# A decoder trunk on eight cores: gates by a hyperbolic tangent, and work moved between three engines

### What is the reference?

```python
def rg_lru(u, h0, w_a, b_a, w_x, b_x, lam):
    ...
    r = jax.nn.sigmoid(jnp.einsum('btnk,nkj->btnj', ub, w_a).reshape(bsz, t, c) + b_a)
    i = jax.nn.sigmoid(jnp.einsum('btnk,nkj->btnj', ub, w_x).reshape(bsz, t, c) + b_x)
    log_a = -LRU_C * r.astype(jnp.float32) * jax.nn.softplus(-lam.astype(jnp.float32))
    a = jnp.exp(log_a)
    mult = jnp.sqrt(-jnp.expm1(2.0 * log_a))
    b = mult * (i * u).astype(jnp.float32)
    ...
    _, h = lax.associative_scan(combine, (a, b), axis=1)

def layer(x, mk, mv, buf_a, buf_b, h0, lw):
    ...
    xn = rms_norm(x, g[0])
    proj = xn @ w_in
    ...
    hb, hc, hh, u, gc, gr = jnp.split(proj, cuts, axis=-1)
    ya, new_a = causal_dwconv(hc * hh, buf_a, conv_a_w)       # width 3
    y_conv = (hb * ya) @ w_conv_out
    uc, new_b = causal_dwconv(u, buf_b, conv_b_w)             # width 4
    uc = uc + conv_b_b
    hseq, h_last = rg_lru(uc, h0, w_gate_a, b_gate_a, w_gate_x, b_gate_x, lru_lambda)
    y_rnn = hseq @ w_rnn_out
    z = jax.nn.sigmoid(gc) * y_conv + jax.nn.sigmoid(gr) * y_rnn
    x = x + rms_norm(z @ w_mix_out, g[1])
    ...
```

### What was edited?

- A sigmoid was three ScalarE functions (Exp, Ln, Exp). It becomes one Tanh of half the argument; "plus one" is put into the VectorE multiplications that use it, and the halves go into constants, into the exponents of `a` and `a2`, into the root (-0.25, 0.25) and into the reading of the mixer's output.
- `sqrt(1 - a2)` was Ln and Exp for each item. It becomes one Sqrt over the two `a2` buffers of two neighbouring items.
- The casts of the convolved input (`ucb`) and of the scan's result (`hsb`) to bf16 go to GpSimd, from VectorE and ScalarE.
- The first tap over G (`ya2`) goes from VectorE to ScalarE, where it stands in front of the previous item's gates. VectorE's second half of the item becomes a step of its own, `ya`.
- The scan comes one item later, and from the seventh item on `scan` and `iu` stand behind the projection step. More buffers hold `a`, `ti` and `uc`.
- Two accumulation banks of norms are kept out of the banks that the gate products use.

```diff
@@ -342,21 +342,32 @@
         s = [("pass", l, p)]
         items = [(t, c) for cp in range(4) for t in early for c in (2 * cp, 2 * cp + 1)]
         n = len(items)
-        for i in range(n + 3):
+        for i in range(n + 4):
             if i < TWO_G:
                 s.append(("halo", items[i][0], l, items[i][1]))
             if TWO_G <= i + 1 < n:
                 s.append(("halo", items[i + 1][0], l, items[i + 1][1]))
+            scans = []
+            if 3 <= i < n + 3:
+                scans.append(("scan", items[i - 3][0], l, items[i - 3][1]))
             if 2 <= i < n + 2:
-                s.append(("scan", *items[i - 2][:1], l, items[i - 2][1]))
+                scans.append(("iu", items[i - 2][0], l, items[i - 2][1]))
+            if i < TWO_G:
+                s += scans
             if i < n:
                 s.append(("proj", items[i][0], l, items[i][1]))
+            if i >= TWO_G:
+                s += scans
             if i == n:
                 s += [("gg", a, l, 0), ("gg", a, l, 1)]
+            if i < n:
+                s.append(("ya", items[i][0], l, items[i][1]))
             if 1 <= i < n + 1:
                 s.append(("gate", items[i - 1][0], l, items[i - 1][1]))
-            if i >= 3:
-                s.append(("hsb", items[i - 3][0], l, items[i - 3][1]))
+            if i >= 2 and i % 2 == 0 and i < n + 1:
+                s.append(("root", items[i - 2][0], l, items[i - 2][1]))
+            if i >= 4:
+                s.append(("hsb", items[i - 4][0], l, items[i - 4][1]))
             if i < n:
                 s.append(("keep", items[i][0], l, items[i][1]))
             s += self.take_left((14, 14, 20, 24)[i] if i < 4 else 7)
...
@@ -534,26 +545,21 @@
             elif k == "gate":
                 e = step[1:]
                 i = self.P.at[("item",) + e]
-                for name, bk, end in (("ga", banks[6], "er"), ("gx", banks[7], "ei")):
+                for name, bk, end in (("ga", banks[6], "r"), ("gx", banks[7], "i")):
                     if bk in P.pinned:
                         P.rotate((name,) + e, "bank", banks[:6], [("act_did", end) + e])
                     else:
                         P.take((name,) + e, [bk], [("act_did", end) + e])
-                P.take(("tr",) + e, [M[0]], [("act_did", "a2e") + e])
-                P.take(("ti",) + e, [M[1]], [("dve_did", "iu1") + e])
-                P.take(("a",) + e, [M[2 + i % 2]], [("dve_did", "hs") + e])
+                P.take(("ti",) + e, [M[i % 2]], [("dve_did", "iu1") + e])
+                P.take(("a",) + e, [M[(2, 3, 6, 7)[i % 4]]], [("pool_did", "hsb") + e, ("pool_did", "carH") + e])
                 P.take(("a2",) + e, [M[4 + i % 2]], [("dve_did", "iu") + e])
...
                 self.pe_group(("yc", t, l, c), W_CO + c // 2, c % 2, t, l, self.R(t))
             elif k == "yr":
                 _, t, l, c = step
-                pe.wait_ge("act_did", "hsb", t, l, NCH - 1)
+                pe.wait_ge("pool_did", "hsb", t, l, NCH - 1)
                 self.pe_group(("yr", t, l, c), W_RO + c // 2, c % 2, t, l, self.R(t)[:, 8:16])
...
@@ -870,7 +877,7 @@
     def pe_gate(self, t, l, c):
         pe = self.pe
         T = self.size(t)[0]
-        pe.wait_ge("dve_did", "ucb", t, l, c)
+        pe.wait_ge("pool_did", "ucb", t, l, c)
...
@@ -1021,15 +1028,24 @@
                 self.act_proj(*step[1:])
             elif k == "gate":
                 self.act_gate(*step[1:])
-            elif k == "hsb":
+            elif k == "ya":
+                _, t, l, c = step
+                T, nseq, L = self.size(t)
+                act.wait_ge("dve_did", "G", t, l, c)
+                self.wait_free(act, "ya", t, l, c)
+                self.act_do(a.activation(out=self.slot("ya", t, l, c)[:, 0:T].rearrange("p (s t) -> p s t", s=nseq),
+                                         in_=self.G3(t, l, c)[:, :, 2:2 + L], func=AF.Copy,
+                                         scale=self.vcol("caw", 3 * l + 2, c)), "ya2", t, l, c)
+            elif k == "root":
                 _, t, l, c = step
                 T = self.size(t)[0]
-                act.wait_ge("dve_did", "hs", t, l, c)
-                self.wait_free(act, "hsb", t, l, c)
-                self.act_do(a.copy(out=self.R(t)[:, 8 + c, 0:T], in_=self.slot("hs", t, l, c)[:, 0:T]), "hsb", t, l, c)
+                act.wait_ge("act_did", "a2e", t, l, c + 1)
+                a2 = self.m[:, 4:6, 0:T]
+                self.act_do(a.activation(out=a2, in_=a2, func=AF.Sqrt, scale=-0.25, bias=self.cst[:, 2:3]), "a2", t, l, c)
+                self.C.mark("act_did", "a2", t, l, c + 1)
...
-                self.act_sigm(("gc",) + step[1:], "tgc", 0.0)
-                self.act_sigm(("gr",) + step[1:], "tgr", 0.0)
+                self.act_tanh("gc", "gc", "tgc", 0.0, *step[1:])
+                self.act_tanh("gr", "gr", "tgr", 0.0, *step[1:])
...
-    def act_sigm(self, key, place, bias):
+    def act_tanh(self, key, bank, place, bias, *e):
 
         act = self.act
...
-        act.wait_ge("pe_did", {"r": "ga", "i": "gx"}.get(key[0], key[0]), *e)
+        T = self.size(e[0])[0]
+        act.wait_ge("pe_did", bank, *e)
         self.wait_free(act, place, *e)
-        self.act_do(a.activation(out=dst, in_=bk, func=AF.Exp, scale=-1.0, bias=bias), "e" + key[0], *e)
-        act.wait_ge("act_did", "e" + key[0], *e)
-        self.act_do(a.activation(out=dst, in_=dst, func=AF.Ln, bias=self.cst[:, 1:2]), "l" + key[0], *e)
-        act.wait_ge("act_did", "l" + key[0], *e)
-        self.act_do(a.activation(out=dst, in_=dst, func=AF.Exp, scale=-1.0), *key)
+        self.act_do(act.eng.activation(out=self.slot(place, *e)[:, 0:T], in_=self.bank(bank, *e)[:, 0:T], func=AF.Tanh,
+                                       scale=0.5, bias=bias), key, *e)
 
...
-        tr, aa, a2 = (self.slot(k, *e)[:, 0:T] for k in ("tr", "a", "a2"))
+        aa, a2 = (self.slot(k, *e)[:, 0:T] for k in ("a", "a2"))
...
-        self.act_sigm(("r",) + e, "tr", der[:, c, 4 * l:4 * l + 1])
-        self.act_sigm(("i",) + e, "ti", der[:, c, 4 * l + 1:4 * l + 2])
+        self.act_tanh("r", "ga", "a2", der[:, c, 4 * l:4 * l + 1], *e)
+        self.act_tanh("i", "gx", "ti", der[:, c, 4 * l + 1:4 * l + 2], *e)
         act.wait_ge("act_did", "r", *e)
         self.wait_free(act, "a", *e)
-        self.act_do(a.activation(out=aa, in_=tr, func=AF.Exp, scale=der[:, c, 4 * l + 2:4 * l + 3]), "a", *e)
-        self.wait_free(act, "a2", *e)
-        self.act_do(a.activation(out=a2, in_=tr, func=AF.Exp, scale=der[:, c, 4 * l + 3:4 * l + 4]), "a2e", *e)
-        act.wait_ge("act_did", "a2e", *e)
-        self.act_do(a.activation(out=a2, in_=a2, func=AF.Ln, scale=-1.0, bias=self.cst[:, 1:2]), "a2l", *e)
-        act.wait_ge("act_did", "a2l", *e)
-        self.act_do(a.activation(out=a2, in_=a2, func=AF.Exp, scale=0.5), "a2", *e)
+        self.act_do(a.activation(out=aa, in_=a2, func=AF.Exp, scale=der[:, c, 4 * l + 2:4 * l + 3],
+                                 bias=der[:, c, 4 * l + 2:4 * l + 3]), "a", *e)
+        act.wait_ge("act_did", "a", *e)
+        self.act_do(a.activation(out=a2, in_=a2, func=AF.Exp, scale=der[:, c, 4 * l + 3:4 * l + 4],
+                                 bias=der[:, c, 4 * l + 3:4 * l + 4]), "a2e", *e)
...
-        self.act_do(act.eng.copy(out=self.mbuf(t, n, c), in_=bk), "m", t, l, n, c)
+        half = 0.5 if n == 1 else 1.0
+        self.act_do(act.eng.activation(out=self.mbuf(t, n, c), in_=bk, func=AF.Copy, scale=half), "m", t, l, n, c)
         self.wait_free(act, "sq", t, l, n, c)
-        self.act_do(act.eng.activation(out=self.sqb(t, l, n, c)[:, 0:T], in_=bk, func=AF.Square), "sq", t, l, n, c)
+        self.act_do(act.eng.activation(out=self.sqb(t, l, n, c)[:, 0:T], in_=bk, func=AF.Square, scale=half),
+                    "sq", t, l, n, c)
...
+            elif k == "ya":
+                self.dve_ya(*step[1:])
+            elif k == "iu":
+                _, t, l, c = step
+                T = self.size(t)[0]
+                uc, ti = self.slot("uc", t, l, c)[:, 0:T], self.slot("ti", t, l, c)[:, 0:T]
+                dve.wait_ge("act_did", "i", t, l, c)
+                dve.wait_ge("pool_did", "ucb", t, l, c)
+                self.dve_do(v.scalar_tensor_tensor(out=uc, in0=ti, scalar=1.0, in1=uc, op0=ALU.add, op1=ALU.mult),
+                            "iu1", t, l, c)
...
-                self.dve_do(v.tensor_tensor(out=tc, in0=self.bank("yc", t, l, c)[:, 0:T], in1=tc, op=ALU.mult), "zc", t, l, c)
+                self.dve_do(v.scalar_tensor_tensor(out=tc, in0=tc, scalar=1.0, in1=self.bank("yc", t, l, c)[:, 0:T],
+                                                   op0=ALU.add, op1=ALU.mult), "zc", t, l, c)
...
-        dve.wait_ge("dve_did", "uc", *e)
-        self.wait_free(dve, "ucb", *e)
-        self.dve_do(v.tensor_copy(out=self.ucb[:, self.P.at[("ucb",) + e][1], 0:T], in_=self.slot("uc", *e)[:, 0:T]),
-                    "ucb", *e)
...
-        dve.wait_ge("dve_did", "G", *e)
```

(80 more changed lines are left out.)

### What does the profiler show before the change?

One profiled execution on the slowest core, in us unless ns is written; L12 is line 12 of the kernel. 1 busy time (PEld: TensorE's weight loads), 2 busy tenths in 40 slices (PEclk: granted clock), 3 DMA queues, 4 the chain that ended last, 5 costly groups with the idle time before them and its releaser, 6 DMA issues.

```text
span 3194.9 us, 46396 instructions; the slowest of 8 cores (3141.5 to 3194.9 us)
## 1 busy us (share of the span) xinstructions
PE 2693.7 (84%) x14434; PEld 1296.6 (41%) x14696; DVE 1713.0 (54%) x3091; ACT 1702.1 (53%) x3289; POOL 329.1 (10%) x843
## 2 busy tenths in 40 slices
PE   5777977899978897899966879778998789779997
PEld 2333434344433343355533445333443334334443
DVE  5883337454288437465257843555635852646513
ACT  5885554543379655532247875554425975554121
POOL 1210000011111100000101100000111111000000
PEclk9888988999989999999988989999999999999887
DMA  6314532189942752145852224234997246313453
GB/s 139 54 27 109 132 81 46 27 138 162 174 128 55 130 96 44 27 86 111 173 119 67 54 58 77 37 58 69 146 174 187 53 82 123 53 27 54 67 97 88
DMA packets 80944, 290.04 MB, mean 91 GB/s; under 512 B 9664, under 2 KB 17984, under 8 KB 78016
## 3 DMA queue, kind: packets, MB, share of 16 engines
q0 software_dynamic: 62640, 227.60, 41.7%
q1 hardware_dynamic: 18064, 59.45, 5.5%
HBM read 485.44 MB, written 29.15 MB: 161 GB/s over the span
## 4 chain that ended last, share of the span: by engine, by line
PE 60%; ACT 13%; DVE 13%; issue 7%; DMA 5%; DVEq 0%; ACTq 0%; POOL 0%; SPq 0%; POOLq 0%
PE ps L811 38%; PE ps L910 10%; PE ps L897 6%; PE ps L823 3%; DVE sb_m L1458 2%; DMA sb_sK<-ck 2%; DMA sb_wring<-w 2%; DVE sb_T L1392 2%; DVE sb_T L1412 2%; ACT sb_m L1157 2%; ACT sb_m L1155 1%; PE ps L959 1%; DVE sb_xB L1471 1%; ACT sb_m L1178 1%; DMA sb_xB<-xp 1%
## 5 line engine op out<-in xcount | busy, mean ns | idle before, releaser
L811 PE MATMUL ps<-sb_xnA,sb_wring 128*128 128x512 bf16 x3116 | 753.3, 397 | 79.9 <-DMA sb_wring<-w 29.2
L811 PE MATMUL ps<-sb_xnB,sb_wring 128*128 128x512 bf16 x3130 | 724.6, 386 | 20.9 <-DVE sb_RA L1417 16.5
L811 PEld LDWEIGHTS ps<-sb_xnA,sb_wring 128*128 128x128 bf16 x3200 | 317.4, 101 | 477.0 <-issue 163.4
L811 PEld LDWEIGHTS ps<-sb_xnB,sb_wring 128*128 128x128 bf16 x3200 | 313.6, 99 | 402.7 <-issue 62.7
L1579 POOL DMA_DIRECT2D sb_wring<-w x368 | 194.8, 534 | 1962.3 <-PE ps L811 972.4
L1458 DVE SCALAR_TENSOR_TENSOR sb_m<-sb_m,sb_vec,sb_T 128x512 f32<-128x512 f32 x192 | 143.1, 745 | 383.2 <-ACT sb_T L1221 334.1
L1188 ACT COPY sb_m<-ps 128x512 f32<-128x512 f32 x192 | 112.5, 586 | 391.9 <-PE ps L910 245.0
L1074 ACT ACTIVATE sb_T<-sb_T 128x512 f32<-128x512 f32 (+1 forms) x220 | 124.3, 565 | 351.3 <-DVE sb_T L1519 350.9
L823 PE MATMUL ps<-sb_sq,sb_ones 128*128 128x512 bf16 x371 | 137.2, 408 | 147.7 <-ACT sb_sq L1199 99.0
L1522 DVE TENSOR_TENSOR sb_T<-ps,sb_T 128x512 f32<-128x512 f32 x176 | 121.6, 691 | 147.5 <-PE ps L811 140.4
L1392 DVE SCALAR_TENSOR_TENSOR sb_T<-sb_T,sb_vec 128x512 f32<-128x512 f32 (+1 forms) x240 | 159.7, 665 | 73.7 <-ACT sb_T L1130 57.0
(11 more groups left out here) (172 smaller groups left out, 3832.0 us busy)
## 6 DMA issues: line engine op xcount, KB each, us to landing
sb_wring<-w POOLq DMA_DIRECT2D x368, 512.0 KB, 8.0
sb_sK<-ck POOLq DMA_DIRECT2D x32, 512.0 KB, 12.6
sb_sV<-cv POOLq DMA_DIRECT2D x32, 512.0 KB, 10.1
sb_xA<-xp SPq DMA_DIRECT2D x2, 2048.0 KB, 10.6
sb_xB<-xp SPq DMA_DIRECT2D x2, 2048.0 KB, 19.1
sb_m<-xp SPq DMA_DIRECT2D x2, 2048.0 KB, 9.7
xscr<-sb_xA SPq DMA_DIRECT2D x8, 512.0 KB, 10.0
xscr<-sb_xB SPq DMA_DIRECT2D x8, 512.0 KB, 2.7
```

The source lines that it names most:

```text
L811: mm = pe.eng.matmul(bk[:, 0:T], w[:, k, half * 128:(half + 1) * 128], src[:, k, 0:T], start=(k == 0), stop=(k == NCH - 1))
```

### How fast was the old version?

| | |
|---|---|
| median of 3 runs | 3169.24 us (3168.82 to 3172.61) |
| the profiled execution | 3196.39 us, span of its slowest core 3194.9 us |
| cores' spans | 3141.5 to 3194.9 us |
| TensorE matmuls busy | 2693.7 us, 84% |
| VectorE busy | 1713.0 us, 54% |
| ScalarE busy | 1702.1 us, 53% |
| GpSimd busy | 329.1 us, 10% |
| chain that ended last, by engine | TensorE 60%, ScalarE 13%, VectorE 13%, issue 7%, DMA 5% |

### What did the forecast say?

A ScalarE-VectorE loop of 9.6 us was to bound large items at their present pitch; small items' 16 us and norms' some 10, less a little regained at pass starts, made about 20 us slower: 3188 us, range 3115 to 3235.

### Did it help?

The changed kernel takes 3231.95 us against 3170.93 before, medians of four executions each. The change costs 61 us; 3188 us was forecast.

A forecast was written before the change was run, and what follows sets the result against it.

The forecast's parts named there:

- Less work on both engines won't help, since the order spends it: Mixer items: ScalarE saves some 3 us an item and VectorE's floor falls near 7.8, but waits between them use this up.
- Two table loads for a pair of items, 1.28 us each: ScalarE in the mixer: Exp and Sqrt take turns in each pair of items, so loads cost 1.3 us an item.
- The loop is 9.6 us, what an item takes now, so large items lose nothing: Mixer items: ScalarE's functions 3.3, loads and half a root 1.9, reads 1.3, VectorE's taps 2.44 and G 0.7 make 9.6 us.
- Every large item takes the same turn: Mixer items: one loop estimate, 9.6 us, was applied to large items alike, without separate terms for a pass's first intervals.
- Small items lose 1 us each, 16 in all: Small mixer items: same table loads but shorter functions, so about 1 us lost each, 16 us in all.
- Norms bring further loads, some 10 us: Norms among the mixer's items: they cause further ScalarE table loads, costing some 10 us.
- The loop closes at the tap alone: Mixer items: ScalarE's tap waits for VectorE's G, and VectorE's next taps for ScalarE's read of the next projection; 9.6 us.
- Less idle at the start of passes gives a little back: Start of the mixer's passes: less idle time returns a little of the loss, leaving about 20 us slower overall.
- GpSimd's casts may slow VectorE: Mixer items: the casts moved to GpSimd may slow VectorE; no size of its own was given.
- The other side, 3105 us if the loop doesn't bind: Mixer: ScalarE's reads run ahead, VectorE sets about 8.6 us an item, 64 large items gain 1 us each; faster: 0.33.

### Why was the prediction right in direction and three times too small?

The main cause of the 61 us is a loop between ScalarE and VectorE that the new order closes, with the root's table loads inside it. It is closed twice: ScalarE's first tap waits for VectorE's product G (`hc * hh`), and the first Tanh waits for the product with the root that frees its buffer and now stands behind G. In steady work a large item takes one turn of the loop: 10.0 us in the mean (9.4 and 10.6 in turn), 9.6 before, though ScalarE works 20 us less in 90. With the tap back on VectorE and scan and product back in front of the projection, loads and casts left as changed, the kernel takes 3170.5 us, and the whole loss is gone. With the loop left and Exp in place of Sqrt, so that the root isn't computed and no load stands in the loop, it takes 3158.2 us.

- **Less work on both engines won't help, since the order spends it**: right. ScalarE's busy time fell from 1702 to 1431 us and VectorE's from 1713 to 1664, and the time rose by 61.
- **Two table loads for a pair of items, 1.28 us each**: right. The trace has 40 in front of the root and 46 in front of Tanh, each 1.283 us. The Trainium skill, "ScalarE: Activation LUTs", section "Table sets: the hidden batching unit", puts exp and tanh in one set and sqrt in another; the trace agrees, with no load between Tanh and Exp of one item.
- **The loop is 9.6 us, what an item takes now, so large items lose nothing**: this step failed, on the size of its terms. Tap and four gate functions were taken at 3.3 us; they take 3.5 and 3.7 in turn, because an Exp of this form takes 0.81 us, and the second starts 0.91 behind the first, not 0.7. The reads, up to VectorE's next tap, were taken at 1.3 and take 1.4. Measured, the loop is 10.0. In the two passes without small items, the time from the first product G to the last grew by 7.2 and 10.0 us over 15 intervals, 0.57 each; for 64 large items that is, as an estimate, 37 us where the forecast had none. An estimate that lands exactly on the present pitch was read as "no change", though 0.4 us of error is 26 us here.
- **Every large item takes the same turn**: only in part. In these two passes the last ten intervals grew by 4.8 and 4.4 us, which is the loop's steady turn; the first five grew by 2.4 and 5.5, among them one from 9.9 to 15.4 us and two from 9.4 and 9.5 to 12.4. The one of 15.4 fell to 12.4 with the weights asked for first, and all three got 0.9 to 1.3 us shorter without the root's loads; the rest of them stays open.
- **Small items lose 1 us each, 16 in all**: too much. With 0.57 taken off for the large ones, the two first passes leave, as an estimate, about 0.5 us for each small item, some 8 us in all.
- **Norms bring further loads, some 10 us**: 8 more in front of the logarithm, 6 more in front of Tanh than in front of the root, and 2 more in front of an Exp of the attention, 21 us of ScalarE's time. What of it reached the end wasn't separated.
- **The loop closes at the tap alone**: incomplete. With the tap back on VectorE the kernel still takes 3210 us: Tanh then waits 3.6 us an item for VectorE's product that frees the root's buffer, and this product stands behind G. The steady turns stay at 9.4 and 10.6 us. The forecast hadn't this second tie.
- **Less idle at the start of passes gives a little back**: the starts, from the first read to the first G, gave 2 us, and the ends, which weren't looked at, took 15. In the second pass of layer 0, 7.0 of these, TensorE waited 10.5 us for a bank held by a late Tanh, ran the next 32 matmuls in 9.8 us at a granted clock of 0.70, so part of the time at the lower of its two levels, 1.2 and 2.4 GHz (32 at 1.00 take 7.07 us), and the last gates, load and root came behind them.
- **GpSimd's casts may slow VectorE**: they do (below), but with the casts left where they are and both ties undone nothing of the loss remained.
- **The other side, 3105 us if the loop doesn't bind**: that kernel could be made. Ties undone and weights asked for before the wait, it takes 3123.2 us at 8.8 us an item. The forecast had 8.6, and missed what kept it at 3170.5 us at first: GpSimd issued weight loads only behind its wait for VectorE's taps. That one line is worth 47 us without the loop; with it, the medians differ by 8, not clear of noise.

### What carries over to other kernels?

Before an operation goes from a full engine to another, write down what each engine must wait for in one turn of the loop, reused buffers included, and add up the closed chains, not the engines: here both engines got less to do and the turn got longer. A table load costs what it delays: in this chain 0.9 us of its 1.28. And before a sum that lands on the present pitch is read as "no change", its terms have to be known to better than the change that matters over all items. A queue that prefetches must not wait for anything else first; that showed here only once the larger wait was gone.

### What did the runs show of the hardware?

- VectorE's product of two SBUF operands took 0.83 us instead of 0.69, and the scan 1.57 instead of 1.28, while a cast of GpSimd ran; its product with a PSUM operand (G) kept 0.68 beside the same cast. GpSimd's own work got longer too: its copy of 3 elements out of the buffer of `u` took 0.90 us in the mean of the 90 us, against 0.19 before, and 1.11 us where it ran beside a scan; that VectorE's accesses are the reason wasn't tested. The Trainium skill, "GPSIMD Engine Reference", section "1. Specifications", says that GpSimd's SBUF interfaces are shared with VectorE, with contention for instructions with two SBUF inputs; the trace agrees: of these instructions only G, with one operand in PSUM, kept its time.
- A cast of 128x512 to bf16 takes GpSimd 0.61 us, about as long as ScalarE's 0.60; VectorE took 0.43.
- A table load costs 1.28 us and hardly more: in the changed kernel the function ahead ended at 1032.48, the load ran from 1032.56 to 1033.84, and the root started at 1033.85. The Trainium skill, "ScalarE: Activation LUTs", section "What ACT_TABLE_LOAD costs", adds a drain of about 1.38 us to each switch, 2.66 in all. Here the measurement decides: 1.37 us from the end of one function to the start of the next.
